# Two x units side by side, 128 stationary columns where 74 were given, and the weights' low part as the last pass, in an eight-core encoder layer

## The diff under test

The first two x units share one pass over the context: the ring brings unit 1 in blocks among the context parts, and two_units() goes over groups of k, unit 0 (with the forget products) and then unit 1. Lambda's chain on ScalarE and VectorE moves ahead of the first unit's evacuation. GpSimd subtracts one half of the low part of the third x unit. The own-row, up (from the second group of 1024 columns on) and down products, and the residual ahead of down, read 128 columns as the stationary operand instead of 74; the 54 beyond are the neighbours in memory, their result rows are not used, and the last tile is padded with zeros or kept at 74. The out products stay at 74 columns. The order of passes becomes high, x low, weights' low, and in out, down and most of up the wait for the low part stands ahead of the third pass alone.

```diff
-for _j, _parts in enumerate(((1, 1, 2), (2, 2), (2, 2), (2, 1, 1))):
+for _j, _parts in enumerate(((1, 1, 1, 1), (2, 2), (2, 2), (2, 2))):
...
             RING.append(("w", 0, 128, 512))
+        elif _at == 4 * W * _j + 2 * W:
+            RING.append(("w", 1, 512 * _j, 512 * _j + 512))
+RING.append(("gates", 0, 0, CW // 2))
 N_PARTS = 3
-for _u in range(1, N_U - N_PARTS):
-    for _c in range(4 if _u == 1 else 1):
-        RING.append(("w", _u, 512 * _c, 512 * _c + 512 if _u == 1 else CW))
...
+for _u in range(2, N_U - N_PARTS):
+    RING.append(("w", _u, 0, CW))
...
+                hi(PLACE["gates", 0])
+                act.wait_ge(vec_in, 16)
+                chain(act.activation(LZ[:, 0, :], VEC[:, V_LAM:V_LAM + NA], ACT.Abs))
+                act.activation(LZ[:, 0, :], LZ[:, 0, :], ACT.Exp, scale=-1.0).then_inc(l_exp, 1)
+                act.wait_ge(l_u, 1)
+                act.activation(LZ[:, 2, :], LZ[:, 1, :], ACT.Ln).then_inc(l_ln, 1)
+                hi(PLACE["w", 2])
                 act.wait_ge(const_done, 2)
...
                 lo(PLACE["w", 2])
-                next_lo(U["x", 0])
+                conv(0)
+                conv_lo(0)
+
+                u = U["x", 2]
+                n = PLACE["w", u]
+                dve.wait_ge(hi_done, n + 1)
+                dve.wait_ge(x2_half, 1)
+                dve.tensor_tensor(lo_of(u, 0, CW // 2), raw_of(n)[0][:, 0:CW // 2], WH[u % NW][:, 0:CW // 2].bitcast(F32), ALU.subtract).then_inc(lo_done, 1)
...
+                pool.wait_ge(hi_done, n + 1)
+                pool.tensor_tensor(lo_of(u, CW // 2, CW), raw_of(n)[0][:, CW // 2:CW], WH[u % NW][:, CW // 2:CW].bitcast(F32), ALU.subtract).then_inc(x2_half, 1)
...
+                def two_units():
+
+                    for k0, k1 in ((0, 2), (2, 4), (4, 8), (8, 12), (12, KT)):
+                        for u in range(2):
+                            for k in range(k0, k1):
+                                pe.wait_ge(lo_done, max(X_PLACE[k], place_of_bank(u, k // 4)) + 1)
+                                a, b = WH[u][:, 128 * k:128 * k + 128], lo_of(u, 128 * k, 128 * k + 128)
+                                for p, (w, x) in enumerate(((a, XH), (a, XL), (b, XH))):
+                                    mm = pe.matmul(PS[:, u, :], w, x[:, k, :], start=(k + p == 0), stop=(k == KT - 1 and p == 2))
+                                if u == 0:
+                                    forget(k)
+                            if k1 == KT:
+                                mm.then_inc(unit_done, 1)
+
+                def columns(t, at, full=True):
+
+                    return t[:, at:at + (128 if full else T)]
+
+                def rows_of(bank, full=True):
+
+                    return PS[0:128 if full else T, bank, :]
...
-                        xh, xl = XH[:, k, O0:W], XL[:, k, O0:W]
-                        for p, (x, w) in enumerate(((xh, WH[s]), (xh, lo_of(u, 0, CW)), (xl, WH[s]))):
+                        xh, xl = columns(X_PARTS, W * k + O0), columns(X_PARTS, W * (KT + k) + O0, k < KT - 1)
+                        for p, (x, w) in enumerate(((xh, WH[s]), (xl, WH[s]), (xh, lo_of(u, 0, CW)))):
...
-                def row_products(u, x_hi, x_lo):
+                def row_products(u, x_hi, x_lo, high_full=False, low_full=False):
...
-                        pe.wait_ge(lo_done, ready("w", u))
-                    passes = ((x_hi, WH[s]), (x_hi, lo_of(u, 0, CW)), (x_lo, WH[s]))
+                        pe.wait_ge(hi_done, ready("w", u))
+                    passes = ((x_hi, WH[s]), (x_lo, WH[s]), (x_hi, lo_of(u, 0, CW)))
...
                         for p, (x, w) in enumerate(passes):
+                            if p == 2:
+                                pe.wait_ge(lo_done, ready("w", u))
                             for c in range(4):
-                                mm = pe.matmul(PS[0:T, 4 + c, :], x, w[:, 512 * c:512 * c + 512], start=False, stop=False)
+                                mm = pe.matmul(rows_of(4 + c, low_full if p == 1 else high_full), x, w[:, 512 * c:512 * c + 512], start=False, stop=False)
...
-                    pe.wait_ge(lo_done, ready("w", u))
+                    pe.wait_ge(*((hi_done if n else lo_done), ready("w", u)))
```

More of the change, by code:

```diff
@@ L25 @@
 W = SEQ
+PAD = 128 - T
 O0 = W - T
@@ L65 @@
             RING.append(("w", 0, 128, 512))
+        elif _at == 4 * W * _j + 2 * W:
+            RING.append(("w", 1, 512 * _j, 512 * _j + 512))
+RING.append(("gates", 0, 0, CW // 2))
 N_PARTS = 3
-for _u in range(1, N_U - N_PARTS):
-    for _c in range(4 if _u == 1 else 1):
-        RING.append(("w", _u, 512 * _c, 512 * _c + 512 if _u == 1 else CW))
-    if _u in (1, U["gate", 4]):
-        RING.append(("gates", 0 if _u == 1 else 1, 0, CW // 2))
+for _u in range(2, N_U - N_PARTS):
+    RING.append(("w", _u, 0, CW))
+    if _u == U["gate", 4]:
+        RING.append(("gates", 1, 0, CW // 2))
 for _u in range(N_U - N_PARTS, N_U):
@@ L83, in place_of_bank @@
     return next(n for n, (kind, i, a, b) in enumerate(RING) if (kind, i) == ("w", u) and a <= 512 * c < b)
-X1_FIRST = RING.index(("w", 1, 0, 512))
+TWO_UNITS = RING.index(("gates", 0, 0, CW // 2))
 X_PLACE = [max(n for n, (kind, i, a, b) in enumerate(RING) if kind == "context" and a <= W * k < b) for k in range(KT)]
@@ L100 @@
 X1_AT = D
-H_AT = X1_AT + KT * T + HT * T
+H_AT = X1_AT + KT * T + PAD + HT * T
 XS_AT = 2 * KT * W - N_XS * CW
@@ L251, in encoder_step @@
         r = Region()
-        XH, XL = (r.sb(f"x_{n}", [128, KT, W], F32R) for n in ("hi", "lo"))
+        X_PARTS = r.sb("x_parts", [128, 2 * KT * W], F32R)
+        XH, XL = (X_PARTS[:, KT * W * p:KT * W * p + KT * W].rearrange("p (k c) -> p k c", c=W) for p in range(2))
         r.close()
@@ L284, in encoder_step @@
         r.sb("own_rows_before", [128, X1_AT])
-        X1H = r.sb("x1_hi", [128, KT, T], F32R)
+        X1_HIGH = r.sb("x1_hi", [128, KT * T + PAD], F32R)
+        X1H = X1_HIGH[:, 0:KT * T].rearrange("p (k c) -> p k c", c=T)
         HF = r.sb("h_t", [128, HT, T])
@@ L411, in encoder_step @@
         bank_done = sem("row_bank_done")
+        x1_end = sem("x1_end_cleared")
+        x2_half = sem("x_2_second_half")
         sc, mx, ex, pn, tp, pt_ev, pv_done, yv, sqd = (
@@ L588, in _ @@
                 act.activation(RSTD[:, 0:1], eps[0:T, :], ACT.Copy)
-                for n in range(X1_FIRST):
+                for n in range(TWO_UNITS):
                     hi(n)
@@ L593, in _ @@
                         act.activation(WF8[:, :, 0:NH], FRAW[:, :, :], ACT.Copy).then_inc(wf_hi, 1)
-                for n in range(X1_FIRST, PLACE["w", 1] + 1):
-                    hi(n)
+                hi(PLACE["gates", 0])
[5 more added lines that the diff above has]
+                hi(PLACE["w", 2])
                 act.wait_ge(const_done, 2)
@@ L606, in _ @@
                         act.activation(Z8[:, :], PS[0:2 * NH, 7, :], ACT.Copy).then_inc(z_copied, 1)
[L607 to L610, removed]
+                        next_hi(U["x", 0])
                     else:
@@ L617, in _ @@
                     act.activation(XCH[:, :], XC[i % 2][:, :], ACT.Copy).then_inc(xc_hi, 1)
[L618 to L623, removed]
+                    if i:
                         next_hi(U["gate", i - 1])
@@ L913, in _ @@
                         dve.tensor_tensor(WF8[:, :, NH:2 * NH], FRAW[:, :, :], WF8[:, :, 0:NH].bitcast(F32), ALU.subtract).then_inc(wf_lo, 1)
-                for n in range(X1_FIRST, PLACE["w", 1] + 1):
-                    lo(n)
                 dve.wait_ge(vec_in, 16)
@@ L919, in _ @@
                 dve.tensor_scalar(half_b[:, 1, :], VEC[:, V_BRX:V_BRX + NA], 0.5, None, ALU.mult)
-                conv(0)
                 lo(PLACE["gates", 0])
@@ L923, in _ @@
                 dve.tensor_scalar(LZ[:, 1, :], LZ[:, 0, :], 1.0, None, ALU.add).then_inc(l_u, 1)
-                conv_lo(0)
                 dve.wait_ge(l_ln, 1)
@@ L1248, in _ @@
                 pool.tensor_tensor(lo_of(u, 0, 3 * 512), raw_of(n)[0][:, 0:3 * 512], WH[u % NW][:, 0:3 * 512].bitcast(F32), ALU.subtract).then_inc(up_half, 1)
+                pool.wait_ge(unit_done, U_UP)
+                pool.memset(X1_HIGH[:, KT * T:KT * T + PAD].bitcast(F32), 0.0).then_inc(x1_end, 1)
             @block.tensor
@@ L1252, in project_t @@
                 def project_t(u, bank, between=()):
-                    if u > 1:
-                        pe.wait_ge(lo_done, ready("w", u))
+                    pe.wait_ge(lo_done, ready("w", u))
                     for k in range(KT):
[L1257 to L1260, removed]
                         a, b = WH[u % NW][:, 128 * k:128 * k + 128], lo_of(u, 128 * k, 128 * k + 128)
@@ L1283, in own_rows @@
                         k = k0 + j
-                        xh, xl = XH[:, k, O0:W], XL[:, k, O0:W]
-                        for p, (x, w) in enumerate(((xh, WH[s]), (xh, lo_of(u, 0, CW)), (xl, WH[s]))):
+                        xh, xl = columns(X_PARTS, W * k + O0), columns(X_PARTS, W * (KT + k) + O0, k < KT - 1)
```

(47 more changed lines are left out.)

## The computation

```python
# one layer; D_MODEL 2048, D_FF 8192, 512 prompt rows and 64 sample rows
a_x, a_g, bq, bk, bv, cq, ck, cv, cf = jnp.split(jnp.einsum('btd,de->bte', x, w_in), SPLITS, axis=-1)
y_A = rglru(conv4(a_x)) * gelu(a_g)          # 8 channel blocks of 128, gates by two 128x128 products each
y_B = chunk_band_attention(bq, bk, bv)       # 4 heads of 128, own chunk and 8 before
y_C = forgetting_attention(cq, ck, cv, cf)   # 4 heads of 128, causal
x = LN1(ALPHA * x + concat(rms(y_A), rms(y_B), rms(y_C)) @ w_out)
x = LN2(ALPHA * x + relu(x @ w_up)**2 @ w_down)
```

## The kernel as it stood

| | |
|---|---|
| runs of the kernel before | 784.16, 787.52, 821.31 us; median 787.52 |
| the profiled execution | 787.09 us, span of its slowest core 785.5 us |
| spans of the eight cores | 780.6 to 785.5 us |
| busy in the span: TensorE, VectorE, ScalarE | 774.1, 572.5, 491.0 us |
| granted TensorE clock, mean by core | 0.999 to 1.000 |
| read from HBM | 205.39 MB, 263 GB/s over the span |

### One profiled run, no edit

The page is one execution under the profiler, slowest core; times in us unless marked ns, Lnnn a source line. Parts: engine busy times, 40 slices in busy tenths (PEclk is TensorE's granted clock), DMA queues, the critical chain, the costliest instruction groups (busy, mean ns, idle before and its releaser), DMA issues.

```text
span 785.5 us, 10180 instructions; the slowest of 8 cores (780.6 to 785.5 us)
## 1 busy us (share of the span) xinstructions
PE 774.1 (99%) x3594; PEld 544.6 (69%) x3594; DVE 572.5 (73%) x498; ACT 491.0 (63%) x449; POOL 60.5 (8%) x73
## 2 busy tenths in 40 slices
PE   7999999999999999999999999999999999999997
PEld 5777777787777887887666666666666666666555
DVE  4789998874744555225879888888887888887777
ACT  5678867854343443224777777777777666666564
POOL 1100101031011322000040000000000000000000
PEclk9999999999999999999999999999999999999999
DMA  8995455577854552599999999999999999999981
GB/s 247 326 323 186 131 166 168 170 195 227 229 158 137 172 159 84 152 269 321 336 344 339 326 332 344 337 343 341 332 338 340 344 338 341 327 346 339 345 270 36
DMA packets 33409, 207.32 MB, mean 264 GB/s; under 512 B 4472, under 2 KB 5452, under 8 KB 10192
## 3 DMA queue, kind: packets, MB, share of 16 engines
q1 hardware_dynamic: 30672, 198.76, 77.8%
q0 software_dynamic: 2544, 7.84, 3.8%
q10 hardware_dynamic: 144, 0.08, 0.0%
HBM read 205.39 MB, written 1.26 MB: 263 GB/s over the span
## 4 chain that ended last, share of the span: by engine, by line
PE 85%; SPq 6%; DMA 5%; DVE 1%; ACT 1%; issue 1%; DVEq 0%; ACTq 0%
PE psum L1529 23%; PE psum L1263 22%; PE psum L1471 16%; SPq L523 6%; PE psum L1288 6%; DMA raw<-in_w_down 4%; PE psum L1317 4%; PE psum L1318 4%; PE psum L1319 4%; PE psum L1300 1%; PE psum L1465 1%; DMA raw_context<-in_x_ctx 1%; PE psum L1370 1%; PE psum L1382 1%; PE psum L1441 1%
## 5 line engine op out<-in xcount | busy, mean ns | idle before, releaser
L838 DVE TENSOR_TENSOR lo<-raw,w_hi 128x2048 fp32r<-128x2048 f32 (+3 forms) x121 | 266.6, 2209 | 78.6 <-ACT w_hi L551 78.1
L551 ACT ACTIVATE w_hi<-raw 128x2048 fp32r<-128x2048 f32 (+3 forms) x122 | 219.3, 1802 | 94.9 <-PE psum L1441 28.3
L1471 PE MATMUL psum<-w_hi,h_parts 128*74 128x512 f32 x488 | 124.2, 393 | 2.8 <-DVE lo L838 1.1
L1263 PE MATMUL psum<-x_hi,w_hi 128*128 128x512 f32 x256 | 102.2, 399 | 0.8 <-DVE x_lo L838 0.8
L1471 PEld LDWEIGHTS psum<-w_hi,h_parts 128*74 128x74 f32 x488 | 68.8, 143 | 47.5 <-issue 6.7
L1263 PE MATMUL psum<-x_lo,w_hi 128*128 128x512 f32 x256 | 99.9, 390 | 0.0
L1263 PE MATMUL psum<-x_hi,lo 128*128 128x512 f32 x240 | 93.7, 390 | 0.0
L838 DVE TENSOR_TENSOR lo_r<-raw_r,w_hi 128x2048 fp32r<-128x2048 f32 (+1 forms) x32 | 71.0, 2225 | 14.7 <-ACT w_hi L551 14.6
L1529 PE MATMUL psum<-w_hi,x_hi 128*74 128x512 f32 x256 | 80.2, 394 | 0.0
L1529 PE MATMUL psum<-w_hi,x_lo 128*74 128x512 f32 x256 | 79.9, 393 | 0.0
L551 ACT ACTIVATE w_hi<-raw_r 128x2048 fp32r<-128x2048 f32 (+1 forms) x32 | 59.6, 1864 | 22.0 <-PE psum L1471 10.2
(11 more groups left out here) (288 smaller groups left out, 1071.2 us busy)
## 6 DMA issues: line engine op xcount, KB each, us to landing
raw<-in_w_in SPq DMA_DIRECT2D x36, 1024.0 KB, 8.1
raw<-in_w_down SPq DMA_DIRECT2D x35, 1024.0 KB, 30.1
raw<-in_w_up SPq DMA_DIRECT2D x32, 1024.0 KB, 19.5
raw_r<-in_w_down SPq DMA_DIRECT2D x15, 1024.0 KB, 30.1
raw_r<-in_w_up SPq DMA_DIRECT2D x13, 1024.0 KB, 20.0
raw_x<-in_w_up SPq DMA_DIRECT2D x12, 1024.0 KB, 18.2
raw<-in_w_out SPq DMA_DIRECT2D x8, 1024.0 KB, 7.0
raw_y<-in_w_up SPq DMA_DIRECT2D x4, 1024.0 KB, 22.0
```

What stands on the lines that cost most here:

```text
L551: act.activation(WH[i % NW][:, a:b], raw, ACT.Copy).then_inc(hi_done, 1)
L838: dve.tensor_tensor(low, raw, high.bitcast(F32), ALU.subtract).then_inc(lo_done, 1)
L1263: mm = pe.matmul(PS[:, bank, :], w, x[:, k, :], start=(k + p == 0), stop=(k == KT - 1 and p == 2))
L1471: mm = pe.matmul(PS[0:T, 4 + c, :], x, w[:, 512 * c:512 * c + 512], start=False, stop=False)
```

## Expected

The prediction took TensorE and, from about 350 us, a full load queue (341 GB/s) as nearly level limits. Gains of 0.6 + 0.2 + 2.0 + 0.3 = 3.1 us took 787.5 to 784.4 us, range 779 to 788.5.

## On the chip

Change in run time: +0.59%.

The changed kernel takes 791.03 us (median of 6 runs, 790.25 to 791.41) against 785.67 us for the kernel before (median of 6, the earlier three among them). The ratio is 1.0059, 95% interval 1.0046 to 1.0073: slower by about 5 us. Runs far above the rest of their kernel (821.31 us of the kernel before, one or two of each kernel in the experiments, and three of the kernel before beside them) were disturbed and have no part in a ratio.

A forecast was written before the change was run, and what follows sets the result against it.

The forecast's parts named there:

- I take the 3.3 ns for the columns' doing: Matmul pace: 227.1 ns with 128 stationary columns against 230.4 with 74, the difference credited to the number of columns.
- the 0.6 and 0.2 us: Gains from cheaper wide matmuls: 0.6 us in gate and q, 0.2 us in the last units of up and down.
- 0.3 us gain: Opening, two x units: matmuls unchanged and TensorE already busy, so only a first gap under 1 us can go.
- strongest way to slower: Opening: unit 0 ends near 38 us, its buffer refills late, VectorE can't catch up, loads shift: 792 us; no separate chance.
- The gain from the weights' low part as the last pass: End of down: starting with the two high passes hides most of VectorE's 2.30 us, a gain of 2.0 us.
- The forecast that loads would swallow most of a gain in up and down: Up and down: 1440 cheaper matmuls would give 4.8 us, mostly becoming waits behind a full load queue; 0.2 us counted.
- the shared pass brings no matmul less: Opening: the two x units need the same matmuls as before, with TensorE busy 20.00 of 20.00 us there.

## Looking back

### Why the prediction was wrong

The prediction was 784.4 us, 3.1 us faster than the 787.5 us it started from, with a range of 779 to 788.5. The kernel became slower, 791.03 us against 785.67. Core 7 stands below for the typical core, as core 2, from which the prediction was read, was the slowest of before and not like the others.

**The main cause is the 128-column stationary operand: it costs 4.2 us.** With the old opening and the order of passes held alike, 128 columns instead of 74 raise the time from 784.54 to 788.79 us; with 74 columns put back in the changed kernel it falls to 786.70 us (from 791.03, in another series of runs). The way of TensorE from the third x unit to the end of down shows the same within one execution: 730.2 us with 128 columns, 725.9 with 74 put back. TensorE is busy 98.5% of the span, so what each matmul takes more goes straight to the end. By stage on core 7: 0.2 us from the third x unit up to the first wide products of up, 1.2 in up (22.30 instead of 22.12 us per 96 matmuls), 1.3 in the residual ahead of down, and 1.6 in down (163.16 to 164.58 us for 708 matmuls, and the rest before and behind).

**The step that failed first: "I take the 3.3 ns for the columns' doing".** The prediction took 227.1 ns a matmul from x units, which hold weights still and move x, and 230.4 ns from up units, which do the reverse, and put the difference down to the number of columns. They differ in what is stationary, what moves, where it lies and how the accumulators alternate. Changed by itself, the width had the other sign: 232.3 ns with 128 columns, 230.4 with 74. So the 0.6 and 0.2 us that the sum took from it were losses. The trace before held a counter-example, the first x unit and the first gate unit behind it on core 7:

```profile
29.47 10.89 PE psum L1263 x48
40.36 2.72 PE psum L1288 x12
```

The x unit holds 128 columns and the gate unit 74, and both take 226.9 and 226.7 ns a matmul; the gate unit's 2.72 us are the same on all eight cores. The weight loads warned too. A weight load, the step that brings the stationary operand into TensorE, is recorded with 143 ns at 74 columns and 188 at 128:

```profile
L1471 PEld LDWEIGHTS psum<-w_hi,h_parts 128*74 128x74 f32 x488 | 69.5, 143 | 42.5
L1263 PEld LDWEIGHTS psum<-x_lo,w_hi 128*128 128x128 f32 x256 | 48.1, 188 | 9.4
```

and the widened products of down in the kernel after:

```profile
L1507 PEld LDWEIGHTS psum<-w_hi,h_parts 128*128 128x128 f32 x488 | 91.6, 188 | 21.3
```

Nothing in these rows loads faster at 128. The Trainium skill, "TensorE: Matmul & The Clock Gate", section "LDWEIGHTS (loading the stationary operand)", puts a load at columns/1.2 ns, which would be 62 and 107 ns. The recorded loads are 81 ns longer than that at either width, and the difference, 45 ns, agrees; the paces of the residual below, 67 and 109 ns a matmul, lie near the two figures. Its section "Weight-path perf modes — Fast Weight Load (FWL) and DoubleRow" has the fast load switched on at 128 weights of a type that isn't FP32; in these float32r products, listed as f32, no run shows a faster one.

**The residual was left out of the sum.** These are the products that add the layer's own input ahead of down; its 32 matmuls move 128 columns each. The pace was 2.15/32 = 67 ns with 74 columns and 3.5/32 = 109 ns with 128, 42 ns more, nearly the whole 45 ns by which the load grew: there the load does not hide behind the matmul. Cost: 1.3 us.

**The second cause is the opening, 1.1 us in the median core and up to 2.6 us (core 0).** The prediction gave 0.3 us gain there and had no term for GpSimd's half. Its strongest way to slower was that VectorE could not catch up and the whole load stream shifted, at 792 us. That number lies near the measured one by luck: no core of the changed kernel waited for a load in down. TensorE did wait in the opening, but for another reason than a busy VectorE. The pass that two x units now share ends the first of them near 35.5 us instead of 29, so its convolution now lies on the path to the first gates; and in that stretch GpSimd subtracts half of a low part. One step of the convolution took 2.71 us beside it, where its neighbours took 0.76; with the half given back to VectorE it took 0.77 us, TensorE's wait went from 2.1 to 0.7 and 0.5 us, and the kernel took 788.05 us. The step ended 0.57 us behind GpSimd's subtraction, as if it had waited for most of it. The Trainium skill, "SBUF — State Buffer", section "Who interferes with whom", says that a VectorE instruction with two SBUF inputs contends with a GpSimd instruction that reads SBUF, and calls the pair of ports that the two share an exclusive lock. The trace agrees: the step reads two tensors, it began 0.37 us behind GpSimd's subtraction, and 0.57 us behind its end it was done, less than the 0.76 us that such a step takes alone.

**The gain from the weights' low part as the last pass, 2.0 us, did not come.** Put alone into the kernel before, this order took 784.54 us against 784.63, a ratio of 0.9994 (0.9984 to 1.0005). The term was read from the end of down on core 2, where TensorE did wait for low parts, 2.7 us in all; six of the other seven cores had not one such wait in down, and where nothing waits for the low part its place is of no account.

**The forecast that loads would swallow most of a gain in up and down was not tested,** as there was no gain. What the waits show is that most cores of the kernel before were bound by TensorE to the end, in spite of a DMA share of 1.00: a full queue did not mean that the reader starved. This is not so everywhere: in the changed kernel with 74 columns and without GpSimd's half, which ran on another chip, five of eight cores waited for weights in down, up to 2.8 us.

**What held:** the shared pass brings no matmul less, and the small first gap that it can close is worth little: at equal width and order of passes, the shared pass without GpSimd's half took 788.05 us and the old opening 788.79, and the third x unit began 0.7 us earlier. With 74 columns and without GpSimd's half the rest of the change is at a ratio of 0.9981 (0.9960 to 1.0001), which is a likely gain and not a shown one.

### What to carry to other kernels

Before a width, an order or an address is given the credit for a pace, look for two rows that differ in it alone; if there are none, the sign is open, and a padded operand is paid in load time wherever the moving side is short. Read waits on several cores before a term is taken from the slowest: in an eight-core kernel its tail may be its own. And work handed to GpSimd is not free for VectorE: don't lay it beside a chain of two-input steps that the critical path waits for.

### What the runs showed of the hardware

- 54 more stationary columns cost 1.9 ns in a matmul that moves 512 columns (230.4 to 232.3 ns) and about 42 ns in one that moves 128 (67 to 109 ns), in float32r. Why the first is not zero, with a recorded load (188 ns) still shorter than the distance between two matmuls, stays open. The load alone can't be it, as the x units load in 188 ns too and keep 227 ns. The first gate unit and two later units of the own rows had 226.7 ns a matmul with either width, others 231 and more.
- A VectorE step with two tensor inputs took 2.71 instead of 0.76 us while GpSimd subtracted for 2.51 us beside it; the two steps ahead of it were not slowed, though the second of them ran into the first 0.27 us of GpSimd's subtraction.
- A short wait can cost more than itself. On core 1 TensorE waited 2.9 us ahead of the first gates, and the granted clock fell to half (1.2 GHz) just behind, for about 3.5 us:

```profile
41.00:44.00 3.00, 0.81 (x4) 0.34 (x2) 2.07 (x3) 0.98 (x2) 0.52 (x1) 1.00 0.98 292
44.00:45.00 1.00, 0.30 (x1) 0.30 (x2) 1.00 (x2) 1.00 (x2) 0.43 (x1) 1.00 1.00 320
45.00:46.00 1.00, 1.00 (x4) 0.79 (x3) 0.90 (x4) 0.94 (x1) 0.33 (x1) 0.56 0.98 336
46.00:47.00 1.00, 1.00 (x3) 0.74 (x3) 0.90 (x2) 0.00 (x0) 0.00 (x0) 0.50 0.97 311
47.00:48.00 1.00, 1.00 (x4) 0.78 (x3) 0.90 (x2) 0.63 (x1) 0.00 (x0) 0.50 0.92 352
48.00:49.00 1.00, 1.00 (x5) 0.82 (x4) 0.90 (x3) 0.99 (x2) 0.00 (x0) 0.73 1.16 378
```

(Columns: stretch, its length, busy time and instructions of TensorE, its weight load, VectorE, ScalarE and GpSimd, granted clock, DMA share, GB/s.) The six gate matmuls took 2.53 us there, where cores 0 and 7 behind such a wait took 1.62, and the x unit behind them 11.57 us instead of 10.89: 1.6 us more on top of the wait. Core 0 waited 3.0 us and kept its full clock, 1.00 in every stretch from 38 to 50 us; core 5 waited 2.1 us and fell to 0.50 as well, while cores 2, 3, 6 and 7 waited 2.1 us and did not. So the length of the wait alone doesn't decide it. In the kernel before no core's clock fell in this stretch, so these drops are part of what the new opening cost.
